# The memory's values multiplied into w_xo once, at tile 0, and the cross attention's exponentials scaled instead of its value products

### What does this kernel compute?

```python
h = _rms_norm(x, norm_xattn_g[l])
m = _rms_norm(mem, norm_mem_g[l])
x = x + _cross_attention(h, m, w_xq[l], w_xkv[l], xq_norm_g[l], xk_norm_g[l], w_xo[l])
...
def _cross_attention(h, m, w_xq, w_xkv, xq_norm_g, xk_norm_g, w_xo):
    B, S, _ = h.shape                                   # 8, 4096, 1024
    M = m.shape[1]                                      # 256
    q = (h @ w_xq).reshape(B, S, XATTN_HEADS, XATTN_HEAD_DIM)          # 4 heads of 256
    kv = (m @ w_xkv).reshape(B, M, 2, XATTN_HEADS, XATTN_HEAD_DIM)
    k, v = kv[:, :, 0], kv[:, :, 1]
    q = _rms_norm(q, xq_norm_g)
    k = _rms_norm(k, xk_norm_g)
    s = jnp.einsum('bshd,bmhd->bhsm', q, k, preferred_element_type=jnp.float32) * (XATTN_HEAD_DIM ** -0.5)
    p = jax.nn.softmax(s, axis=-1).astype(v.dtype)
    o = jnp.einsum('bhsm,bmhd->bshd', p, v).reshape(B, S, D_MODEL)
    return o @ w_xo
```

### What was edited?

The memory's values are kept transposed (XVT, head channels on the partitions; XV had memory rows there). At tile 0, each of the four w_xo slabs is multiplied by the values of each head (fold_memory_values, 16 matmuls of 256 columns a slab) into two PSUM banks, which ScalarE and VectorE in turn copy back over the slab; the store of the slab to kept_d waits for that. In each tile the value matmuls of the cross attention are gone: VectorE multiplies the exponentials in PT by RDEN and writes XO, which the projection multiplies with the folded slabs. The exponentials of heads 2 and 3 wait for VectorE's multiplies of heads 0 and 1, where they waited for the value matmuls. Sums, scores, roots and value projections stand in another order on TensorE and ScalarE. Declarations of semaphores are left out of the diff.

```diff
@@ -263,7 +263,7 @@
     OT = sb("OT", [P, 2, 4, P], BF16)
     KR = sb("KR", [P, 2, S], BF16)
     XK = sb("XK", [P, 8, 256], BF16)
-    XV = sb("XV", [P, 2, D], BF16)
+    XVT = sb("XVT", [P, 8, 256], BF16)
     WR = sb("WR", [P, SLOTS, 2048], BF16)
     XT = sb("XT", [P, KC, T], F32)
     XS = sb("XS", [P, 4, T], F32)
...
@@ -433,7 +433,7 @@
                 for half in range(2):
                     weight(("down", i, 2 * g + half), w_dn[2 * g + half], pe_dn, 16 * i + 2 * g + half + 1)
 
-    changed = [first["out", 0, j] for j in range(4)]
+    changed = [first[kind, 0, j] for kind in ("out", "xo") for j in range(4)]
 
     def w_slot(n):
         cols = loads[n][0].shape[1]
@@ -555,6 +555,9 @@
                 refill("v", a, 1)
             if main:
                 for j in range(4):
+                    if i == 0:
+                        sp.wait_ge(v_fx, 2 * j + 2)
+                        store(first["xo", 0, j], a_fx, 2 * j + 2)
                     refill("xo", i, j)
             if a == 0:
                 sp.wait_ge(v_fin, 8)
@@ -777,9 +780,9 @@
         def memory_values(bank, j, k0, k1):
             wt = w_slot(first["xkv", 4 + j]).rearrange("p (k n) -> p k n", n=256)
             for k in range(k0, k1):
-                for mt in range(2):
-                    mm = pe.matmul(PSB[bank][:, mt * 256:(mt + 1) * 256], HT[:, k, mt * 128:(mt + 1) * 128], wt[:, k, :],
-                                   start=(k == 0 and mt == 0), stop=(k == KC - 1 and mt == 1))
+                for dc in range(2):
+                    mm = pe.matmul(PSB[bank][:, dc * 256:(dc + 1) * 256], wt[:, k, dc * 128:(dc + 1) * 128], HT[:, k, 0:256],
+                                   start=(k == 0 and dc == 0), stop=(k == KC - 1 and dc == 1))
             if k1 == KC:
                 mm.then_inc(pe_mv, 1)
 
@@ -795,6 +798,23 @@
                 mm = pe.matmul(DD[3][:, g * 256:(g + 1) * 256], PW[:, g, :], wt[:, g, :], start=(g % 2 == 0),
                                stop=(g % 2 == 1))
             mm.then_inc(pe_fo, 1)
+
+        def fold_memory_values(j):
+
+            wt = weights("xo", 0, j)
+            if j == 0:
+                pe.wait_ge(v_empty, ENTRY0[0])
+                pe.wait_ge(v_xqd, 8)
+                pe.wait_ge(a_r2, 32)
+            for h in range(4):
+                if 4 * j + h >= 2:
+                    pe.wait_ge((a_fx, v_fx)[h % 2], 2 * j + h // 2)
+                for mt in range(2):
+                    for dc in range(2):
+                        mm = pe.matmul(PSB[(3, 7)[h % 2]][:, mt * 256:(mt + 1) * 256],
+                                       XVT[:, 2 * h + dc, mt * 128:(mt + 1) * 128], wt[:, 2 * h + dc, :],
+                                       start=(mt + dc == 0), stop=(mt + dc == 2))
+                mm.then_inc(pe_fx, 1)
 
         def first_norm(c):
 
@@ -912,32 +932,24 @@
                                    start=(dc == 0), stop=(dc == 1))
                 mm.then_inc(pe_xs, 1)
 
-        def cross_values(i, hd, ahead):
+        def cross_sums(i, hd):
             pe.wait_ge(a_xpt, 8 * i + 2 * hd + 2)
             if hd == 0:
                 pe.wait_ge(v_xqd, 8 * i + 8)
-                if ahead:
-                    pe.wait_ge(a_r2, 16 * (i + 1) + 15)
-                else:
-                    pe.wait_ge(a_xr2, 8 * i + 7)
             else:
                 pe.wait_ge(a_rden, 8 * i + 2 * hd - 1)
             for mt in range(2):
                 mm = pe.matmul(PSB[2], ONES, PT[:, (2 * hd + mt) % 4, :], start=(mt == 0), stop=(mt == 1))
             mm.then_inc(pe_xd, 1)
-            for dch in range(2):
-                if hd:
-                    pe.wait_ge(v_xod, 8 * i + 2 * hd - 1 + dch)
-                for mt in range(2):
-                    mm = pe.matmul(PSB[(3, 7)[dch]], XV[:, mt, (hd * 2 + dch) * 128:(hd * 2 + dch + 1) * 128],
-                                   PT[:, (2 * hd + mt) % 4, :], start=(mt == 0), stop=(mt == 1))
-                mm.then_inc(pe_xo, 1)
 
         def xo_project(i, oc):
             if oc >= 3:
                 pe.wait_ge(v_xadd, 16 * i + 8 + oc - 2)
             wt = weights("xo", i, oc // 2) if oc % 2 == 0 else w_slot(first["xo", i, oc // 2]).rearrange(
                 "p (k n) -> p k n", n=256)
+            if i == 0 and oc % 2 == 0:
+                pe.wait_ge(a_fx, oc + 2)
+                pe.wait_ge(v_fx, oc + 2)
             for k in range(KC):
                 if oc == 0:
                     pe.wait_ge(v_xod, 8 * i + k + 1)
@@ -991,26 +1003,37 @@
             if ahead:
                 values(a, 1, wt)
                 qk_rotate(a, 7)
+            if main:
+                cross_sums(i, 0)
+            if ahead:
                 values(a, 2, wt)
                 values(a, 3, wt)
             if main:
-                cross_values(i, 0, ahead)
                 cross_scores(i, 2)
+                cross_sums(i, 1)
             if ahead:
                 wt = weights("v", a, 1)
                 values(a, 4, wt)
                 if not main:
                     memory_square(0)
+            if i == 0:
+                fold_memory_values(0)
+            if main:
+                cross_scores(i, 3)
+                cross_sums(i, 2)
+            if ahead:
                 values(a, 5, wt)
                 if not main:
                     memory_square(1)
-            if main:
-                cross_values(i, 1, ahead)
-                cross_scores(i, 3)
+            if i == 0:
+                fold_memory_values(1)
             if ahead:
                 values(a, 6, wt)
             if main:
-                cross_values(i, 2, ahead)
+                cross_sums(i, 3)
+            if i == 0:
+                fold_memory_values(2)
+                fold_memory_values(3)
             if ahead:
                 values(a, 7, wt)
             if not main:
@@ -1019,7 +1042,6 @@
             if main:
                 if ahead and a >= 2:
                     gates(a)
-                cross_values(i, 3, ahead)
                 for oc in range(8):
                     xo_project(i, oc)
                     if ahead and a >= 2 and oc in (2, 3, 5, 6):
@@ -1215,6 +1237,11 @@
             act.wait_ge(pe_fo, j + 1)
             act.activation(w_slot(first["out", 0, j])[:, 0:1024], DD[3][:], AF.Copy).then_inc(a_fo, 1)
 
+        def folded_memory_values(j):
+            for h in (0, 2):
+                act.wait_ge(pe_fx, 4 * j + h + 1)
+                act.activation(w_slot(first["xo", 0, j])[:, h * 512:(h + 1) * 512], PSB[3], AF.Copy).then_inc(a_fx, 1)
+
         def norm(i, which, bank):
             act.wait_ge(pe_ss, 16 * i + 8 * which + 8)
             act.wait_ge(v_ht, 16 * i + 8 * which)
@@ -1266,7 +1293,8 @@
                 n = 2 * hd + mt
                 act.wait_ge(pe_xs, 8 * i + n + 1)
                 if hd >= 2:
-                    act.wait_ge(pe_xo, 8 * i + 2 * (hd - 2) + 2)
+                    act.wait_ge(pe_xd, 4 * i + hd - 1)
+                    act.wait_ge(v_xod, 8 * i + 2 * (hd - 2) + 2)
                 act.activation(PT[:, n % 4, :], PSB[mt], AF.Exp, scale=1.0 / 16.0).then_inc(a_xpt, 1)
 
         def cross_root(i, hd):
@@ -1321,24 +1349,35 @@
                 cross_scores(i, 1)
             if ahead:
                 values(a, 1)
+            if main:
+                cross_root(i, 0)
+            if ahead:
                 values(a, 2)
                 values(a, 3)
             if main:
-                cross_root(i, 0)
                 cross_scores(i, 2)
+                cross_root(i, 1)
             if ahead:
                 values(a, 4)
                 if not main:
                     memory_square(0)
                     memory_square(1)
+            if i == 0:
+                folded_memory_values(0)
+            if main:
+                cross_scores(i, 3)
+                cross_root(i, 2)
+            if ahead:
                 values(a, 5)
-            if main:
-                cross_root(i, 1)
-                cross_scores(i, 3)
+            if i == 0:
+                folded_memory_values(1)
             if ahead:
                 values(a, 6)
             if main:
-                cross_root(i, 2)
+                cross_root(i, 3)
+            if i == 0:
+                folded_memory_values(2)
+                folded_memory_values(3)
             if ahead:
                 values(a, 7)
             if not main:
@@ -1346,7 +1385,6 @@
                     memory_square(c)
                 memory_root()
             if main:
-                cross_root(i, 3)
                 for oc in range(8):
                     added_squares(i, 16 * i + 8, oc)
                     if ahead and a >= 2 and oc in (2, 3, 5, 6):
@@ -1552,9 +1590,13 @@
                 dve.wait_ge(st_k, 64 * (i + 2))
                 for h in range(2):
                     dve.wait_ge(ld_k[h], 16 * (1 + 2 * (i + 1)))
-            for dch in range(2):
-                dve.wait_ge(pe_xo, 8 * i + 2 * hd + dch + 1)
```

(26 more changed lines are left out.)

### What does the profiler show before the change?

One profiled execution on the slowest core, in us unless ns is written; L12 is line 12 of the kernel. 1 busy time (PEld: TensorE's weight loads), 2 busy tenths in 40 slices (PEclk: granted clock), 3 DMA queues, 4 the chain that ended last, 5 costly groups with the idle time before them and its releaser, 6 DMA issues.

```text
span 2304.9 us, 45382 instructions; the slowest of 8 cores (2291.5 to 2304.9 us)
## 1 busy us (share of the span) xinstructions
PE 2113.3 (92%) x14006; PEld 1047.5 (45%) x14006; DVE 1410.4 (61%) x2586; ACT 1404.2 (61%) x2314; POOL 529.2 (23%) x479
## 2 busy tenths in 40 slices
PE   4879878998899999999999999999999999998899
PEld 1534334443444445444454445544455454553333
DVE  5646983769537793568726687276762656712494
ACT  4445553655546666467756678566786668883451
POOL 1300660018200370005500063000540003400041
PEclk9889999999899999999999999999999999999999
DMA  9888998468673545634455354653435623334244
GB/s 214 151 207 183 210 183 213 154 151 214 162 216 99 173 122 150 188 123 144 125 183 156 115 147 132 174 151 121 134 108 156 191 86 108 106 106 147 76 144 138
DMA packets 133718, 349.29 MB, mean 152 GB/s; under 512 B 15472, under 2 KB 22384, under 8 KB 133104
## 3 DMA queue, kind: packets, MB, share of 16 engines
q1 hardware_dynamic: 120032, 305.07, 43.6%
q0 software_dynamic: 13456, 41.33, 11.3%
HBM read 337.20 MB, written 48.76 MB: 167 GB/s over the span
## 4 chain that ended last, share of the span: by engine, by line
PE 70%; DVE 13%; issue 8%; ACT 6%; DMA 2%; DVEq 0%; SPq 0%; ACTq 0%; POOL 0%; POOLq 0%
PE dd L753 29%; PE dd L1143 12%; PE dd L1066 7%; PE dd L892 5%; PE dd L1087 4%; PE dd L944 3%; DVE SCR L1658 3%; PE dd L844 2%; DVE SCR L1702 2%; DVE HT L1469 1%; ACT PT L1377 1%; DMA XS<-xT 1%; PE dd L911 1%; PE dd L1071 1%; PE dd L806 1%
## 5 line engine op out<-in xcount | busy, mean ns | idle before, releaser
L753 PE MATMUL dd<-HT,WR 128*128 128x512 bf16 x3160 | 743.5, 383 | 38.8 <-DVE SCR L1661 22.6
L733 POOL TENSOR_TENSOR SCR<-SCR 128x512 f32<-128x512 f32 x176 | 269.2, 1530 | 1330.7 <-DVE SCR L1664 1330.4
L753 PEld LDWEIGHTS dd<-HT,WR 128*128 128x128 bf16 x3160 | 296.0, 98 | 398.7 <-issue 93.2
L1377 ACT ACTIVATE PT<-dd 128x1024 bf16<-128x1024 f32 (+2 forms) x387 | 366.1, 960 | 120.2 <-PE dd L1066 77.3
L1391 ACT ACTIVATE SCR<-dd,VEC 128x512 f32<-128x512 f32 x352 | 273.8, 779 | 202.7 <-PE dd L753 148.2
L1143 PE MATMUL dd<-SCR,WR 128*128 128x512 bf16 x1320 | 317.6, 379 | 4.1 <-DVE SCR L1661 2.5
L1658 DVE SCALAR_TENSOR_TENSOR SCR<-dd,VEC,SCR 128x511 f32<-128x511 f32 x352 | 261.6, 743 | 81.9 <-ACT ZZ L1392 77.9
L1661 DVE SCALAR_TENSOR_TENSOR SCR<-dd,VEC,SCR 128x510 f32<-128x510 f32 x352 | 263.3, 748 | 37.5 <-DVE SCR L1658 0.9
L1066 PE MATMUL dd<-QTA,KR 80*128 80x512 bf16 x896 | 269.4, 382 | 11.8 <-ACT PT L1377 4.3
L1212 ACT ACTIVATE SCR<-XT 128x512 bf16<-128x512 f32 x128 | 80.5, 629 | 286.6 <-DVE XT L1476 276.4
L1377 ACT ACTIVATE SCR<-dd 128x1024 bf16<-128x1024 f32 (+2 forms) x189 | 176.4, 933 | 40.7 <-PE dd L1066 28.2
(11 more groups left out here) (164 smaller groups left out, 2659.4 us busy)
## 6 DMA issues: line engine op xcount, KB each, us to landing
WR<-kept_d SPq DMA_DIRECT2D x223, 512.0 KB, 4.3
WR<-kept_d SPq DMA_DIRECT2D x102, 352.0 KB, 3.5
XS<-xT SPq DMA_DIRECT2D x112, 256.0 KB, 4.6
WR<-kept_d SPq DMA_DIRECT2D x73, 256.0 KB, 3.6
XT<-xT SPq DMA_DIRECT2D x64, 256.0 KB, 5.5
yT<-OST SPq DMA_DIRECT2D x64, 256.0 KB, 5.0
kept_d<-WR SPq DMA_DIRECT2D x26, 512.0 KB, 7.9
WR<-w_up POOLq DMA_DIRECT2D x23, 512.0 KB, 14.0
```

What stands on the lines that cost most here:

```text
L733: pool.tensor_tensor(VL[m % 3], GA[m % 3], VL[m % 3], op=ALU.mult).then_inc(g_mul, 1)
L753: mm = pe.matmul(PSB[bank][:, 0:cols], wt[:, k, cc * 128:(cc + 1) * 128], src[:, k, 0:cols], start=(k == 0), stop=(k == KC - 1))
L1377: act.activation(PT3[m % 3][:, 0:end], DD[m % 2][:, 0:end], AF.Exp, scale=0.125).then_inc(a_pt, 1)
```

### What were the times without the change?

| what | value |
|---|---|
| times measured | 2588.46 us median of 3 (2309.28 to 2592.71) |
| time of the profiled execution | 2305.97 us |
| its span, slowest core (all cores) | 2304.9 us (2291.5 to 2304.9) |
| TensorE matmul busy | 2113.3 us, 92% |
| VectorE busy | 1410.4 us, 61% |
| ScalarE busy | 1404.2 us, 61% |
| chain that ended last, by engine | PE 70%, DVE 13%, issue 8%, ACT 6%, DMA 2% |

### Did it help?

Slower: a run takes 0.84% more time than it did.

The changed kernel took 2331.1 us (median of 4 runs, 2330.09 to 2332.43). Against the kernel before the ratio is 1.0084, 95% interval 1.0045 to 1.0122: slower by 0.8%, some 19.4 us (2331.1 less 2331.1/1.0084).

What follows compares the result with a forecast made beforehand. TensorE was taken to bound the kernel as a whole, but a loop of multiplies, exponentials, Ln and Exp the cross attention's end. 2306 + 11.5 + 6.5 + 2 = 2326 us; predicted 2325 us, range 2309 to 2340.

Steps and rivals of the forecast that it cites:

- the price of the fold: Tile 0: fold matmuls 7 to 8 us, and TensorE waiting for evacuations inside each slab; projection about 11.5 us later.
- The sum: Whole kernel: 2306 us plus 11.5 (tile 0), 6.5 (six middle tiles) and 2 (last tile) gives 2326 us.
- The last tile: Tile 7, where no rope work hides the loop: two exponential pairs more, +2 us.
- the loop in the middle tiles: Cross attention, six middle tiles: multiplies, exponentials, Ln and Exp take 3.9 us twice, then 2.9; +1.1 us a tile, +6.5.
- the multiply's price: VectorE's multiplies in the cross attention: they keep their 0.65 us, as one operand stays f32.
- The way to the other side: Cross-attention stretches: if TensorE's work set the pace, 27.6 less 8 us gained, about 2286 us; no separate chance given.

### Where the prediction failed, and what of it held

**The main cause.** Two things made the change a loss. First, in the changed kernel the cross attention's end is set by a serial loop through shared buffers, and not by TensorE. VectorE's two multiplies of a head free the buffers for the exponentials two heads on; ScalarE then makes those exponentials, and Ln and Exp of the sum, which wait for the same multiplies to free the single reciprocal buffer; the next multiplies wait for that. In a middle tile the multiplies of successive heads start 3.79, 3.78 and 2.81 us apart, so the 3.45 us of value matmuls saved in each tile came back as waits and as matmuls at a lower granted clock, and tiles 1 to 6 became 0.99 us longer each. Second, the fold is paid for at tile 0: 13.7 us more up to the end of the xo projection and 3.1 us in the stretch behind it, the larger part of the loss.

The runs show both. With eight exponential buffers the period fell to 2.81 us and tiles 1 to 6 by 2.05 us each; with a second reciprocal buffer as well they were 4.98 us shorter each than in the changed kernel, and the kernel took 2295.3 us, 0.6% faster than before the change. With the value matmuls put back and unread, the stages did not lengthen (39.06 for 39.05 us). Without any fold, and with nothing else changed, the kernel took 2312.3 us, 0.25% slower than before.

**The step that failed: the price of the fold.** The sum gave tile 0 a term of 11.5 us, for the fold and TensorE's waits inside it, and gave the stretch behind it nothing. Together they measured 16.8 us. The projection's end came 13.7 us later: 12.25 us go when the fold is left out, and 1.45 us stay, in a tile that had no term for the loop. The stretch behind grew by 3.1 us in the median of the cores. The folded slabs are stored only after the last evacuations, and first-use loads of w_up need those slots. TensorE waited 8 to 15 us for w_up, depending on the core, where seven of the eight cores had waited for none. Other waits shrank meanwhile. With w_xo stored ahead of the fold the waits for w_up went, and the stretch fell from 177.3 to 173.0 us. The waits are clear of doubt; the size of 3.1 us is less so, as the cores of one kernel lie 8 to 12 us apart in this stretch.

**The last tile was mis-sized too.** The forecast was +2 us, from two exponential pairs more in the loop; it measured +3.4. The loop gave 1.7 us and TensorE's clock another 1.7. Lines of TensorE in tile 7, before and then changed, and the granted clock of the stretch after the wait and of the one behind the 17 matmuls (columns: stretch, its length, busy us of PE, PEld, DVE, ACT and POOL with instructions, PEclk, DMA share, GB/s):

```profile
2157.56 3.83 PE L944 MATMUL dd<-SCR,WR 128*128 128x512 bf16 x17 [0.22 <-DVE SCR L1557]
```

```profile
2166.01 0.59 PE L942 MATMUL dd<-PT,CB 128*128 128x512 bf16 x2 [1.55 <-ACT SCR L1304]
...
2170.33 0.38 PE L956 MATMUL dd<-SCR,WR 128*128 128x512 bf16 x1 [1.83 <-DVE SCR L1594]
2170.93 5.52 PE L956 MATMUL dd<-SCR,WR 128*128 128x512 bf16 x17 [0.23 <-DVE SCR L1594]
...
2170.90:2174.60 3.70, 3.67 (x10) 1.40 (x11) 0.69 (x1) 0.63 (x1) 0.00 (x0) 0.57 0.00 0
2176.50:2180.30 3.80, 3.80 (x19) 1.76 (x18) 1.38 (x2) 1.26 (x2) 0.00 (x0) 1.00 0.42 126
```

The same 17 matmuls took 5.52 us instead of 3.83 (as on every core of the changed kernel whose matmul records are complete), at a granted clock of 0.57, near the lower of the two levels, 1.2 GHz, after TensorE had idled through 1.55 and 1.83 us of the loop: 1.7 us. The kernel without the fold has the same code in this tile and shows the two parts side by side: on four cores the 17 matmuls took 3.83 us and the stage 31.3 us, 1.7 above the 29.58 of the kernel before, and on the other four 5.52 and 34.1 us. Core 1 and core 0 of it:

```profile
2156.26 2.46 PE L950 MATMUL dd<-SCR,WR 128*128 128x512 bf16 x6
2159.79 0.38 PE L950 MATMUL dd<-SCR,WR 128*128 128x512 bf16 x1 [1.06 <-DVE SCR L1574]
2160.39 3.83 PE L950 MATMUL dd<-SCR,WR 128*128 128x512 bf16 x17 [0.22 <-DVE SCR L1574]
```

```profile
2157.15 0.38 PE L950 MATMUL dd<-SCR,WR 128*128 128x512 bf16 x1 [1.83 <-DVE SCR L1574]
2157.75 5.52 PE L950 MATMUL dd<-SCR,WR 128*128 128x512 bf16 x17 [0.23 <-DVE SCR L1574]
```

On core 1 the low clock had come earlier (the first six matmuls of the projection at a granted clock of 0.60) and was over before the wait for the multiplies ended. The Trainium skill, page "TensorE: Matmul & The Clock Gate", section "Part 1: The HAM clock gate", says that the idle engine is clocked down and that activity releases it. The trace agrees: 0.57 right after the waits, 1.00 (2.4 GHz) once the 17 matmuls had run.

**What held: the loop in the middle tiles.** The forecast was periods of 3.9, 3.9 and 2.9 us and 1.1 us more a tile, 6.5 us in six; it is 3.79, 3.78 and 2.81 us, and 5.9 us in six. It came from laying out durations of existing rows in the new order of waits, with VectorE's rope work as the fixed start.

**What held: the multiply's price.** Two multiplies were to stay at 1.3 us though they now read the exponentials from SBUF and no longer a product from PSUM; the trace has 1.29 us in both kernels. The Trainium skill, page "VectorE: DVE Perf Modes", section "The perf-mode tier table (the rule you actually need)", gives `tensor_tensor` one rate for fp32 in SBUF and for any operand in PSUM. The trace agrees, one operand here being f32.

**The sum.** The forecast was 20 us more on a base of 2306 us. The ratio of the timed executions gives 19.4 us, but its interval reaches from 10 to 28 us, so the match confirms no term. The two profiled executions lie 24.1 us apart (2305.97 and 2330.09 us), and the stages named above add up to 26.1 us: the terms were 6 us short, 5.3 of them at tile 0 and behind it. The way to the other side, a gain of 20 us because TensorE's work sets the pace, does not hold for the middle and last tiles, where the unread matmuls cost the stages nothing.

### What carries over to other kernels?

When matmuls leave a stage, ask what stands between the same two points without them: here the last consumer of the exponentials changed from TensorE (0.86 us for a head's four value matmuls) to VectorE (1.29 us for its two multiplies, after the rope work), and each buffer was held longer. Give such a buffer a spare at the same time; here two spares in space that was free turned a loss of 0.8% into a gain of 0.6%. Whether the spares alone would have gained in the kernel before was not run, and it is worth running first, as that kernel's multiplies waited for the reciprocal too. Work done once also holds its operands' slots and delays what is stored and loaded behind it: 64 matmuls of 7 to 8 us cost 17 to 20 us here.

### What did the runs show that was not expected?

A slow TensorE clock off the path cost nothing here. In tile 4 of the changed kernel, scores, sums and values ran at a granted clock of 0.55 after a wait of 2.61 us, and the loop did not notice (columns: stretch, its length, busy us of PE, PEld, DVE, ACT and POOL with instructions, PEclk, DMA share, GB/s):

```profile
1281.00:1283.60 2.60, 0.02 (x1) 0.00 (x1) 1.29 (x2) 1.20 (x3) 0.00 (x0) 1.00 0.44 178
1283.60:1287.40 3.80, 3.77 (x14) 1.93 (x15) 1.29 (x2) 2.49 (x6) 0.00 (x0) 0.55 0.00 0
1287.40:1292.80 5.40, 5.20 (x59) 3.12 (x57) 2.59 (x4) 3.03 (x7) 0.00 (x0) 1.00 0.14 49
```

With the value matmuls put back and unread, 16 of the same matmuls of this stretch took 1.91 us where they take 2.63 us here, and the stage was as long (39.06 for 39.05 us). In tile 7 the same drop met the projection, and cost 1.7 us.
